# Attention core: VectorE's normalisation of the last step put ahead of the maximum of the present step

### What is the reference?

```python
s_loc = jnp.where(valid, jnp.einsum('bqkgd,bskd->bkgqs', qb, kb), -jnp.inf)    # 128 queries, a band of keys
s_ctx = jnp.einsum('bqkgd,bskd->bkgqs', qb, kc)                                # 256 keys of the context
s_snk = jnp.broadcast_to(sink_l[None, :, :, None, None], s_ctx.shape[:-1] + (1,))
p = jax.nn.softmax(jnp.concatenate([s_loc, s_ctx, s_snk], -1), axis=-1)        # the sink takes a share of the sum
return (jnp.einsum('bkgqs,bskd->bqkgd', p[..., :span], vb)
        + jnp.einsum('bkgqs,bskd->bqkgd', p[..., span:span + n_ctx], vc))
```

### Which lines change?

In VectorE's program of the attention core, the block that normalises p of step i-1 now stands ahead of the block that takes the maximum of step i. Both blocks are unchanged in themselves, and so are the other engines' programs.

```diff
-                    if i < len(pairs):
-                        t, qt = pairs[i]
-                        mx, nm, es = (ast[:, k, i % 4, :] for k in (0, 1, 2))
-                        eng.wait_ge(score_ready, dve.next(score_ready))
-                        eng.tensor_reduce(mx, banks[:, 2 * (i % 2):2 * (i % 2) + 2, 0:keys(qt) * P], AX.X, ALU.max).then_inc(dve.own, dve.step())
-                        eng.wait_ge(dve.own, dve.count())
-                        eng.scalar_tensor_tensor(nm, mx, -A_SCALE, nsink[:, slot, 2 * t:2 * t + 2], ALU.mult, ALU.min).then_inc(dve.own, dve.step())
-                        eng.wait_ge(dve.own, dve.count())
-                        eng.tensor_tensor(es, sink[:, slot, 2 * t:2 * t + 2], nm, ALU.add).then_inc(nm_ready, 1)
                     if 0 <= i - 1 < len(pairs):
                         j = i - 1
                         es, total, rec = (ast[:, k, j % 4, :] for k in (2, 3, 4))
...
                             ins = eng.tensor_scalar(pj, pj, ast[:, 4, j % 4, m:m + 1], None, ALU.mult)
                         ins.then_inc(p_ready, 1)
+                    if i < len(pairs):
+                        t, qt = pairs[i]
+                        mx, nm, es = (ast[:, k, i % 4, :] for k in (0, 1, 2))
+                        eng.wait_ge(score_ready, dve.next(score_ready))
+                        eng.tensor_reduce(mx, banks[:, 2 * (i % 2):2 * (i % 2) + 2, 0:keys(qt) * P], AX.X, ALU.max).then_inc(dve.own, dve.step())
+                        eng.wait_ge(dve.own, dve.count())
+                        eng.scalar_tensor_tensor(nm, mx, -A_SCALE, nsink[:, slot, 2 * t:2 * t + 2], ALU.mult, ALU.min).then_inc(dve.own, dve.step())
+                        eng.wait_ge(dve.own, dve.count())
+                        eng.tensor_tensor(es, sink[:, slot, 2 * t:2 * t + 2], nm, ALU.add).then_inc(nm_ready, 1)
```

### Where does the old version spend its time?

The page is one execution under the profiler, slowest core; times in us unless marked ns, Lnnn a source line. Parts: engine busy times, 40 slices in busy tenths (PEclk is TensorE's granted clock), DMA queues, the critical chain, the costliest instruction groups (busy, mean ns, idle before and its releaser), DMA issues. The chain is left out here.

```text
span 2808.9 us, 45504 instructions
## 1 busy us (share of the span) xinstructions
PE 2617.1 (93%) x16413; PEld 2105.6 (75%) x16413; DVE 1166.7 (42%) x2177; ACT 828.2 (29%) x1556; POOL 1559.1 (56%) x1601
## 2 busy tenths in 40 slices
PE   6999999999899799999999989898999999787998
PEld 4766677787687699767778768896677787677997
DVE  2364322222469677432222320584322222463555
ACT  2253322211540444142210132351312211353542
POOL 2402666666558222466667656785666665715664
PEclk8999999999999899999999989999999999898998
DMA  6343455423123000255542222002455422201553
GB/s 243 115 132 123 156 172 167 155 91 102 50 76 90 31 2 2 90 165 179 177 132 95 75 63 90 31 1 75 152 178 179 150 90 90 75 31 61 180 177 108
DMA packets 217162, 305.61 MB, mean 109 GB/s; under 512 B 7331, under 2 KB 155550, under 8 KB 217023
## 3 DMA queue, kind: packets, MB, share of 16 engines
q1 hardware_dynamic: 179007, 228.16, 24.6%
q10 hardware_dynamic: 38016, 75.50, 8.3%
HBM read 302.60 MB, written 1.05 MB: 108 GB/s over the span
## 5 line engine op out<-in xcount | busy, mean ns | idle before, releaser
L589 POOL TENSOR_TENSOR w_lo<-w_raw,w_hi 128x512 fp32r<-128x512 f32 x688 | 900.6, 1309 | 102.3 <-POOL w_hi L586 82.2
L586 POOL TENSOR_SCALAR w_hi<-w_raw 128x512 fp32r<-128x512 f32 x688 | 450.7, 655 | 880.5 <-PE bank L1090 597.0
L1090 PE MATMUL bank<-u_lo,w_hi 128*128 128x512 f32 (+1 forms) x2144 | 810.8, 378 | 31.2 <-DVE u_lo L1765 20.2
L1090 PE MATMUL bank<-u_hi,w_lo 128*128 128x512 f32 (+1 forms) x2144 | 793.6, 370 | 0.0
L1090 PE MATMUL bank<-u_hi,w_hi 128*128 128x512 f32 (+1 forms) x2144 | 793.3, 370 | 0.0
L1090 PEld LDWEIGHTS bank<-u_lo,w_hi 128*128 128x128 f32 x2144 | 410.5, 191 | 167.3 <-issue 89.7
L1090 PEld LDWEIGHTS bank<-u_hi,w_hi 128*128 128x128 f32 x2144 | 410.4, 191 | 68.9
L1090 PEld LDWEIGHTS bank<-u_hi,w_lo 128*128 128x128 f32 x2144 | 411.4, 192 | 63.2
L1673 PE MATMUL bank<-gs_lo,w_hi 128*128 128x512 f32 (+1 forms) x576 | 211.4, 367 | 2.2 <-POOL w_lo L589 2.2
L1673 PE MATMUL bank<-gs_hi,w_lo 128*128 128x512 f32 (+1 forms) x576 | 210.8, 366 | 0.0
L1673 PE MATMUL bank<-gs_hi,w_hi 128*128 128x512 f32 (+1 forms) x576 | 210.8, 366 | 0.0
(11 more groups left out here) (334 smaller groups left out, 3835.8 us busy)
## 6 DMA issues: line engine op xcount, KB each, us to landing
w_raw<-in_ffn_w_up SPq DMA_DIRECT2D x88, 1024.0 KB, 7.2
ada_w<-in_ada_w ACTq DMA_DIRECT2D x72, 1024.0 KB, 5.2
w_raw<-in_ffn_w_down SPq DMA_DIRECT2D x44, 1024.0 KB, 4.9
ada_w<-in_ada_w SPq DMA_DIRECT2D x16, 1024.0 KB, 5.1
w_raw<-in_gdn_w_in SPq DMA_DIRECT2D x16, 1024.0 KB, 5.7
w_raw<-in_attn_w_qkv SPq DMA_DIRECT2D x12, 1024.0 KB, 5.0
w_raw<-in_gla_w_in SPq DMA_DIRECT2D x12, 1024.0 KB, 5.3
ada<-in_ada_w SPq DMA_DIRECT2D x8, 1024.0 KB, 13.4
```

The source lines that it names most:

```text
L586: eng.tensor_scalar(w_hi[:, q, :], src, 1.0, 0.0, ALU.mult, ALU.add).then_inc(pool.own, pool.step())
L589: eng.tensor_tensor(w_lo[:, q, :], src, w_hi[:, q, :].bitcast(F32), ALU.subtract).then_inc(w_split, 1)
L1090: mm = eng.matmul(bank[banks[m]][:, T], w[:, q, c:c + P], v[:, k, T], start=(k == 0 and n == 0), stop=(k == KT - 1 and n == 2))
```

### How long did it take before?

| | before |
|---|---|
| time, median of 3 | 2803.31 us (2802.9 to 2812.05) |
| the profiled execution's own time | 2810.65 us |
| its span | 2808.9 us |
| TensorE busy | 2617.1 us (93%) |
| GpSimd busy | 1559.1 us (56%) |
| VectorE busy | 1166.7 us (42%) |
| ScalarE busy | 828.2 us (29%) |

### Faster or slower?

The kernel now needs 0.93% more time.

The changed kernel takes 2828.01 us (median of 4 runs, 2826.53 to 2833.5), the kernel before on the same chip 2806.77 us (4 runs, 2802.9 to 2812.05): ratio 1.0093, 95% interval [1.0071, 1.0115]. That is 21 us by the two medians (whose quotient is 1.0076, inside the interval) and 26 us by the ratio; the kernel before ran twice at about 2803 and twice at 2810 to 2812 us, so its median of four is a loose one.

The account below looks back on a forecast made before the run. The prediction took a closed ring of exponentials, normalisation and maximum to bound both attention cores: plus 11 and plus 2 us in the first, plus 10 in the second, sum plus 23 less about 1 at the ends; 2825 us, range 2815 to 2838.

Parts of the forecast that it names:

- The ring of exponentials, normalisation and maximum: In both attention cores these three no longer overlap; in the second, two full steps take some 9.4 us instead of 7.89.
- What had overlapped before: In the cores of the kernel before, the maximum of step i ran while ScalarE took the exponentials of step i-1.
- First core, plus 13 us: Core of 32 steps: four steps take about 16.4 us instead of 15.0; eight rounds give plus 11, the first steps plus 2.
- Second core, plus 10 us: Core of 16 steps: plus 1.5 us for every two steps, and the first steps, which ran freely before; together plus 10.
- No giveback behind the cores: Behind the attention cores nothing waits on anything that this time prefetches, so none of the loss comes back.
- The way to the other side: In the cores, earlier p saves TensorE's 0.4 us wait per two steps, about 9 us, giving 2794 us; faster 0.02.
- About 1 us back at the ends: At the ends of the cores p comes earlier to the transposes, which takes about 1 us off the loss.

### Why was the prediction right, and where its terms were off?

The main cause: with the normalisation ahead of the maximum, VectorE and ScalarE take turns. The exponentials of step i wait for the maximum of step i, which stands behind the normalisation of step i-1, which waits for the exponentials of step i-1. This ring takes 9.4 us for two full steps (of 512 keys), where the order before took 7.88, and the two attention cores grew by 12.3 and 14.4 us from their first to their last maximum. The kernel went from 2806.77 to 2828.01 us, ratio 1.0093 [1.0071, 1.0115]; 2825 us (2815 to 2838) had been forecast.

- *The ring of exponentials, normalisation and maximum, 9.4 us for two steps.* Right, and shown from both sides. With the two scalings alone moved behind the maximum, and the order else as changed, the kernel took 2804.47 us, as before (ratio 1.0001). With the scalings done twice in the changed order two steps went from 9.4 to 11.0 us, twice the 0.79 us that a second pair of scalings takes; with the scalings done twice in the order before they went from 7.88 to 8.44 only. So VectorE's work as such is not what costs the time.
- *What had overlapped before.* The prediction said that the maximum of step i had run beside the exponentials of step i-1. That was wrong for the steady steps. In the trace of the kernel before, exponentials ended at 2518.78, and the timeline goes on:

```profile
2519.43 1.21 DVE L1832 TENSOR_REDUCE ast<-bank 128x2 f32<-128x1024 f32 x1
...
2520.95 0.16 DVE L1842 TENSOR_TENSOR ast<-ast 128x2 f32<-128x2 f32 x1
2521.07 0.20 ACT L736 ACTIVATE ast<-ast 128x2 f32<-128x2 f32 x1 [0.54 <-DVE ast L1836]
...
2521.34 0.88 DVE L1848 TENSOR_SCALAR ap<-ap,ast 128x512 f32<-128x512 f32 x2
```

The maximum started 0.65 us behind the end of the exponentials anyway. What ran side by side was the normalisation (2520.95 to 2522.22) and the exponentials of the next step (from 2521.07). With a wait for the exponentials put ahead of the maximum, and nothing else changed, the kernel took 2805.2 us, ratio 1.0006 [0.9993, 1.0019]: the wait is free, the work behind it and ahead of the maximum is not. The sum came out all the same, since it was made of the whole ring and compared with the measured two steps of before, not with what had overlapped.
- *First core, plus 13 us.* Measured plus 12.3 from the first to the last maximum: a round of four steps (two of 512 keys, two of 256) went from 14.9 to 16.4 us, as forecast. The two parts were off in opposite ways: the first six steps, while the pipeline filled, cost 3.8 us where 2 had been put, and the steps behind them 8.4 us where 11 had been put, since eight rounds had been counted and little more than six lie behind the filling. That the sum is so near is in part luck.
- *Second core, plus 10 us.* Measured plus 14.4. The steady part was right: 7.8 us over ten steps, where the forecast 1.5 us for two steps makes 7.5. That left about 2.5 us for the first five steps, which was too little: before, the five maxima behind the first came within 15.4 us (2476.3 to 2491.7), with the first p·v only at 2488.0; in the ring each step takes its 4.4 us from the first on, 22.1 us in all, so plus 6.6 us.
- *No giveback behind the cores.* The prediction saw nothing behind the cores that the longer cores would help. The two profiled executions alone would show one, as the stretch between the cores was 9 us shorter in the changed kernel. But in the five traces other than that of the kernel before this stretch takes 2227 to 2232 us, and two of these five, of kernels as fast as before, have cores about as short (112.6 to 113.2 and 57 us, where before had 112.7 and 55). So the longer 2237 us belong to that one execution and not to the change. In that trace the granted clock stood at its lower level, half of the upper one, for more of the time: 190 us against 162 to 177 us in the changed kernel and in the two kernels that ran as fast as before. Of these 190 us 137 lie in the stretch between the cores, against 113 to 126 us there in the five others, and TensorE was busy there for 2121.7 us with the matmuls that took the others 2113.2 to 2114.5. That the clock made this execution long fits these numbers; no run tested it.
- *The way to the other side: the cores were held by p coming late to the transposes, and an earlier p would make the kernel faster.* In the changed kernel p does come earlier, normalised 1.30 us behind the end of its exponentials (2519.16 to 2520.46) where it took 3.44 (2518.78 to 2522.22). It is worth nothing within the steps, since TensorE then waits for the ring. In the changed kernel the scores lay finished from 2518.60 to 2520.38 before VectorE turned to them: it stood in its program at the wait for the exponentials. The Trainium skill says, in "PSUM — Partial Sum Buffer", section "Engine vs sequencer instructions", that the queues of ScalarE, VectorE and GpSimd are strictly first in, first out; this trace agrees, with 1.78 us for which finished scores stayed behind a normalisation.
- *About 1 us back at the ends, where p comes earlier.* From the first maximum of a core to the first matmul of the output projection behind it, the changed kernel is 11.2 and 13.6 us longer than before, together 1.9 us less than between the first and the last maximum. How much of that is the earlier p stays open, as the granted clock was at its lower level at some of these ends in either trace.

How large the loss is: the two medians of four runs give 21 us, the comparison 19.9 to 32.3 us (its interval times 2806.77). The traces speak for about 25: from the first maximum to the output projection the two cores are 24.8 us longer than before, and the changed kernel's span of 2825.7 us is 25.2 us above the 2800.5 us that both the kernel with the wait alone moved and the kernel with the scalings put behind the maximum took. Against 2801.89 us, the median of 20 later runs of the kernel before, the changed kernel's 2828.01 are 26.1 us.

### What carries over to other kernels?

In a software pipeline over engines that each keep their program order, write down the ring that closes through two of them: here A's result of step i-1, B's work on it, B's work that lets A begin step i. Work of B that A does not need for its next step belongs behind the work that A does need, also where its consumer is another engine and would like it sooner. The test that finds out is cheap: move the one suspected block to the other side of the release, and double it on either side; here a pair of scalings cost its full 0.79 us a step within the ring and about a third of that outside it.

### What did the runs show of the hardware?

A fall of the granted clock can add time that no ring explains. With the scalings done twice in the changed order TensorE's clock stood at 0.50 of full speed, the lower of its two levels, from 279.0 to 292.6 us, at the end of the first core; there the last p·v took 3.68 us, where the changed kernel took 1.97, and the matmuls of the output projection started 0.43 us apart instead of 0.23. The run fell from 21.8 to 27.5 us behind the changed kernel. TensorE had been busy for 11.7 of the 17 us ahead of the fall; in the changed kernel it was busy for 12.0 of the 17 us ahead of the output projection, and its clock stayed at full speed there and for the next 27 us. So busy time alone does not tell in these rows why it fell.

The same lower clock can cost almost nothing. In the second core of the changed kernel a p·v took 3.47 us instead of 1.97, with the granted clock at 0.76 from 2524 to 2531 us, and two of the maxima behind it lay 5.09 us apart instead of 5.01: TensorE had slack there, as the 2.29 us show that it idled ahead of that p·v.

In the changed kernel two scalings of 0.48 us each take 0.88 us on VectorE, and the maximum behind them starts 0.08 us before their end: by the trace an operation starts before the last one has ended. A second pair of scalings moves what follows by 0.79 us; the sum of the four busy times would overstate a ring by that.
